# The low parts of two weight slots move from VectorE to GpSimd in the tails behind three layer norms

## The chip, the cores and the metric

One core of one Trainium2 chip. The metric is the device time of one execution of the whole program in microseconds (us), lower is better. Engines: TensorE (PE, its weight loads are PEld), VectorE (DVE), ScalarE (ACT), GpSimd (POOL), SyncE (SP, here only the issuer of DMAs).

## What is computed

A two-layer decoder trunk in float32 for a prompt of 512 tokens and a sample group of 32 tokens, 544 token columns in all. What matters here is the end of each half layer:

```python
for l in range(DEPTH):                      # DEPTH = 2
    mix = mixer(x) @ w_out                  # layer 0: gated MLP + memory attention; layer 1: sparse attention + memory
    x = layer_norm(ALPHA * x + mix, ln1_g[l], ln1_b[l])
    x = layer_norm(ALPHA * x + sq_relu_mlp(x, w_up[l], w_down[l]), ln2_g[l], ln2_b[l])
    ...                                     # after layer 0: x @ w_kv_shared
```

A layer norm takes mean and variance over the 1024 features of a token.

## The kernel before

Features lie on the 128 partitions, in eight groups (`KD` = 8); tokens lie along the columns, 544 of them (`TOK`), in two halves of 272 (`HALF`). The residual is `resid`, a tile per feature group.

Every float32 matrix product is made of three products of rounded operands: a value is split into a high part (fp32r) and a low part, and hi·hi, hi·lo and lo·hi are added up in PSUM. The weights come in 94 slots of 128 × 2048 values, 1 MB each. A slot passes through two buffers (even and odd slots): SP loads it to `w_raw`, ScalarE rounds it to `w_hi` (`split_hi`, L281), VectorE subtracts to `w_lo` (`split_lo`, L288, through `dve_split`, L298). `hi_ready` and `split_ready` count the slots whose high and low parts are done. TensorE waits for `split_ready` before it uses a slot, ScalarE for the tiles of the slot before last before it writes `w_hi` again, and SP for `split_ready` before it loads into the same `w_raw` again.

Each engine has its own instruction list, written out by hand, and works through it in order; semaphores join them. The four layer norms of the trunk are made by halves of the tokens: `pe_tail`, `act_tail`, `dve_tail` and `pool_tail` (L490 to L630) with j = 0 to 3. TensorE computes the last tiles of the projection for the first half of the tokens, then for the second half. `TAIL` (4, 2, 4, 2) is how many output tiles are cut this way. While the second half's products run, the first half is normed:

- GpSimd adds up the first half's values and squares (`tail_sums`, L404 and L407); TensorE adds them over the partitions (L428); ScalarE copies the mean out (L434).
- GpSimd centres eight feature groups of the half (L582) and then adds up the second half's values and squares (`tail_sums` again, two additions a tile).
- VectorE makes the variance (L443, L446), ScalarE the root (L439), VectorE the reciprocal (L452). Then VectorE makes the low part of the next slot, `nxt` (L619): the first slot behind the norm.
- VectorE scales eight groups (L600), ScalarE adds the bias and rounds to `x_hi` (L544), VectorE makes `x_lo` (L605). In front of the fifth group it adds the remaining tiles of the second half to the residual (L533 or L535).
- VectorE makes the low part of slot `nxt + 1` (L627). ScalarE makes the high parts of both slots in `act_tail`, in front of the norm and behind it.
- The same mean, centring, variance and norm for the second half, then GpSimd adds the bias to `resid` for the first half (L590) and ScalarE for the second (L572).

Behind tail 0 and tail 2 TensorE goes on with the first two slots of the MLP (`first_slots` in `pe_mlp`): slot `nxt` for the first half, group by group as `ln_lo` rises, slot `nxt + 1` for the first half, then both for the second half. Behind tail 1 it goes on with the shared K/V projection (`pe_kv_first`). Tail 3 has no next slot (`next_slot` gives None).

Of the kernel before, what the change touches and what calls it, by code (L numbers as in the profile page):

```python
# [19 lines left out]
F32 = mybir.dt.float32  # L20
# [3 lines left out]
ALU = mybir.AluOpType  # L24
# [117 lines left out]
def build(nc, w, o, scratch):  # L142
    with ExitStack() as ctx:
        base = [(nc.sbuf_base + 31) // 32 * 32]

        def sb(name, shape, dt=F32, at=None):
            size = int(np.prod(shape[1:])) * 4
            if at is None:
                at = base[0]
                base[0] += (size + 31) // 32 * 32  # L150
            addr[name] = at
            return nc.alloc_sbuf_tensor_at(name, shape, dt, offset=at)
# [3 lines left out]
        def sem(name):  # L156
            return ctx.enter_context(nc.semaphore(name))
# [8 lines left out]
        w_raw = sb("w_raw", [P, 2, SLOT])  # L166
        w_hi = sb("w_hi", [P, 2, SLOT], F32R)
        w_lo = sb("w_lo", [P, 2, SLOT], F32R)
# [55 lines left out]
        hi_ready = sem("hi_ready")  # L224
        split_ready = sem("split_ready")
# [36 lines left out]
        def out_of(t):  # L262

            n = sum(x == dve_reads[t] for x in dve_reads[:t + 1])
            return (read_dve if dve_reads[t] else read_act), n
# [9 lines left out]
        def slot_k(s):  # L275
            return max(ks.stop for _, ks, _ in slots[s])

        def slot_n(s):
            return slot_k(s) * slots[s][0][2].shape[-1]
# [8 lines left out]
        def split_lo(dve, s1, par, n):  # L288

            dve.wait_ge(hi_ready, s1)  # L290
            nc.vector.tensor_tensor(w_lo[:, par, 0:n], w_raw[:, par, 0:n], w_hi[:, par, 0:n].bitcast(F32),  # L291
                                    ALU.subtract).then_inc(split_ready, 1)
# [5 lines left out]
        def dve_split(dve, s):  # L298
            if s < N_SLOTS:
                split_lo(dve, s + 1, s % 2, slot_n(s))  # L300
# [82 lines left out]
        TAIL = [4, 2, 4, 2]  # L383

        def cols_of(half):
            return slice(half * HALF, (half + 1) * HALF)
# [13 lines left out]
        def pool_sums(pool, src, par, ready, ready_at, ln, step, cols=slice(0, TOK)):  # L400

            pool.wait_ge(ready, ready_at)
            pool.wait_ge(sum1_done, sums_at(ln) + step)
            nc.gpsimd.tensor_tensor(sum1[:, cols], sum1[:, cols], src, ALU.add).then_inc(sum1_done, 1)  # L404
            pool.wait_ge(sq_ready, sum(LN_STEPS[:ln]) + step + 1)
            pool.wait_ge(sum2_done, sums_at(ln) + step)
            nc.gpsimd.tensor_tensor(sum2[:, cols], sum2[:, cols], sq[:, par, cols], ALU.add).then_inc(sum2_done, 1)  # L407
# [33 lines left out]
        def dve_var(dve, n, used, n_feat, cols, banks):  # L441
            dve.wait_ge(mean_ready, n)
            c = dve_chain(nc.vector.tensor_tensor(tmp[:, 1, cols], mean[:, cols], mean[:, cols], ALU.mult))  # L443
            dve.wait_ge(dve_step, c)
            dve.wait_ge(sums_used, used)
            nc.vector.scalar_tensor_tensor(out=tmp[:, 0, cols].rearrange("p (h t) -> p h t", t=HALF), in0=ps[:, banks, 0:HALF],  # L446
                                           scalar=1.0 / n_feat, in1=tmp[:, 1, cols].rearrange("p (h t) -> p h t", t=HALF),
                                           op0=ALU.mult, op1=ALU.subtract).then_inc(var_ready, 1)

        def dve_rstd(dve, n, cols):  # L450
            dve.wait_ge(std_ready, n)
            c = dve_chain(nc.vector.reciprocal(rstd[:, cols], tmp[:, 0, cols]))  # L452
            dve.wait_ge(dve_step, c)
# [3 lines left out]
        def stat_no(j, half):  # L457
            return 2 + 2 * j + half

        def half_no(j, half):  # L460
            return 16 * j + KD * half

        def tail_tiles(j):
            first = [T_OUTA + 4, T_MLP0 + 46, T_OUTB + 4, T_MLP1 + 46][j]
            return [(first + i, KD - TAIL[j] + i) for i in range(TAIL[j])]

        def tail_base(j):
            return sum(TAIL[:j])

        def next_slot(j):  # L470
            return [W_MLP0, W_KV, W_MLP1, None][j]
# [47 lines left out]
        def tail_sums(pool, j, i, half):  # L519
            t, m = tail_tiles(j)[i]  # L520
            ready = out_of(t) if half else (tail_read, tail_base(j) + i + 1)
            step = KD - TAIL[j] + half * TAIL[j] + i
            pool_sums(pool, resid[:, m, cols_of(half)], step % 2, *ready, j + 1, step, cols_of(half))

        def tail_add(dve, j, i, half):
            t, m = tail_tiles(j)[i]
            r, out = resid[:, m, cols_of(half)], ps[:, tail_bank(j, i, half), 0:HALF]
            if half:
                dve.wait_ge(tile_done, t + 1)
            else:  # L530
                dve.wait_ge(tail_done, tail_base(j) + i + 1)
            if TAIL[j] == 4:
                ins = nc.vector.scalar_tensor_tensor(out=r, in0=r, scalar=ALPHA, in1=out, op0=ALU.mult, op1=ALU.add)  # L533
            else:
                ins = nc.vector.tensor_tensor(r, r, out, ALU.add)  # L535
            ins.then_inc(read_dve if half else tail_read, 1)

        def ln_used(j, half):
            return sums_used_by(j + 1) + 2 * half
# [7 lines left out]
        def act_tail(act, j):  # L547
# [20 lines left out]
            if j < 3:  # L568
                for m in range(KD):
                    act.wait_ge(ln_lo, half_no(j, 1) + m + 1)  # L570
                    r = resid[:, m, cols_of(1)]
                    nc.scalar.activation(r, r, ACT.Identity, bias=lnp[:, 16 * j + 8 + m:16 * j + 9 + m]).then_inc(ln_whole, 1)  # L572

        def pool_tail(pool, j):
            per = TAIL[j] // 2
            for i in range(TAIL[j]):
                tail_sums(pool, j, i, 0)
            for half in range(2):
                pool.wait_ge(mean_ready, stat_no(j, half))
                for m in range(KD):  # L580
                    r = resid[:, m, cols_of(half)]
                    nc.gpsimd.tensor_tensor(r, r, mean[:, cols_of(half)], ALU.subtract).then_inc(centred, 1)  # L582
                if half == 0:
                    for i in range(TAIL[j]):
                        tail_sums(pool, j, i, 1)
            if j < 3:
                for m in range(KD):
                    pool.wait_ge(ln_lo, half_no(j, 0) + m + 1)
                    r = resid[:, m, cols_of(0)]
                    nc.gpsimd.tensor_scalar(r, r, lnp[:, 16 * j + 8 + m:16 * j + 9 + m], None, ALU.add).then_inc(ln_whole, 1)  # L590
# [17 lines left out]
                                                   op1=ALU.subtract).then_inc(ln_lo, 1)  # L608

        def dve_tail(dve, j):  # L610
            per, nxt = TAIL[j] // 2, next_slot(j)
            for i in range(TAIL[j]):
                tail_add(dve, j, i, 0)
            dve_var(dve, stat_no(j, 0), ln_used(j, 0) + 2, D, cols_of(0), slice(6, 7))
            for i in range(per):
                tail_add(dve, j, i, 1)
            dve_rstd(dve, stat_no(j, 0), cols_of(0))
            if nxt is not None:
                dve_split(dve, nxt)  # L619

            def last_adds():
                for i in range(per, 2 * per):
                    tail_add(dve, j, i, 1)

            dve_norm(dve, j, 0, last_adds)
            if nxt is not None:
                dve_split(dve, nxt + 1)  # L627
            dve_var(dve, stat_no(j, 1), ln_used(j, 1) + 2, D, cols_of(1), slice(7, 8))
            dve_rstd(dve, stat_no(j, 1), cols_of(1))
            dve_norm(dve, j, 1)  # L630
# [1142 lines left out]
        def pool_out(pool, l):  # L1773
            t0 = T_OUTA if l == 0 else T_OUTB
            pool_clear_sums(pool, 2 * l + 1)
            for m in range(4):
                pool_sums(pool, resid[:, m, :], m % 2, *out_of(t0 + m), 2 * l + 1, m)
            pool_tail(pool, 2 * l)
# [797 lines left out]
        @block.gpsimd  # L2576
        def _(pool):
            pool_stage0(pool)
            pool_stage1(pool)
            pool_stage2(pool)  # L2580
            pool_out(pool, 0)
            pool_mlp(pool, 0)
            pool_tail(pool, 1)
            pool_stage3(pool)
            pool_stage4(pool)
            pool_out(pool, 1)
            pool_mlp(pool, 1)
            pool_tail(pool, 3)
# [74 lines left out]
```

## Time and profile before

| | |
|---|---|
| median of 3 runs | 2064.4 us (2063.8 to 2072.15) |
| profiled execution, device time | 2067.08 us |
| its span in the trace | 2065.3 us |
| mean granted clock of TensorE | 0.934 |
| busy: PE / DVE / ACT / POOL | 1827.3 / 725.9 / 642.2 / 458.3 us |

The profile is of one execution. Starts are in us from the span's start. A row of the timeline is start, duration, engine, line of the kernel, operation, output and inputs, shape, how many instructions in a row are merged (x3), and in brackets how long the engine stood idle before and what released it. A merged row lasts from the first start to the last end. The tails in question lie at about 480 to 527, 881 to 918 and 1634 to 1681 us.

### The profile page before, as it was taken

What the parts mean: (1) busy time and instruction counts of PE and PEld (TensorE: products, weight loads), DVE (VectorE), ACT (ScalarE), POOL (GpSimd) and SP (SyncE); (2) the same over time, 40 slices, a digit from 0 to 9 for tenths busy, and PEclk for the clock granted to TensorE, in tenths of its full rate; (3) what the DMA queues carried; (4) which work ended last, traced back from release to release, by engine and by line L of the source; (5) the groups of instructions that cost most, each with busy time, mean ns of one, the idle gap of its engine ahead of it and who ended that gap; (6) DMA issues with size and microseconds to landing.
All of it is one profiled execution on the core that took longest, in us unless ns stands there. A gap on an engine that the chain in (4) does not pass through costs nothing.

```text
span 2065.3 us, 30874 instructions
## 1 busy us (share of the span) xinstructions
PE 1827.3 (88%) x12488; PEld 1555.8 (75%) x12488; DVE 725.9 (35%) x1409; ACT 642.2 (31%) x1213; POOL 458.3 (22%) x517
## 2 busy tenths in 40 slices
PE   3999996788999999969997888778888999999997
PEld 2554996378999999959985555434444989999996
DVE  2233415326322232252112342354444453223225
ACT  2232332323421232132222121244444343113312
POOL 0000024427310011251122000032222651001224
PEclk9999998699999999989997888868889999999998
DMA  9221333411232223313206343200000222332221
GB/s 283 108 95 41 115 101 99 146 62 62 82 101 83 82 81 93 91 41 112 80 17 178 150 156 122 62 21 1 11 11 25 78 82 82 84 100 82 82 82 44
DMA packets 147971, 176.94 MB, mean 86 GB/s; under 512 B 6220, under 2 KB 139480, under 8 KB 144888
## 3 DMA queue, kind: packets, MB, share of 16 engines
q1 hardware_dynamic: 138568, 113.24, 18.8%
q0 software_dynamic: 9296, 62.21, 8.5%
q8 instruction: 75, 1.23, 0.2%
q14 instruction: 32, 0.26, 0.0%
HBM read 166.61 MB, written 15.05 MB: 88 GB/s over the span
## 4 chain that ended last, share of the span: by engine, by line
PE 78%; DVE 11%; ACT 3%; issue 3%; SPq 2%; POOL 1%; DMA 1%; DVEq 0%; ACTq 0%; POOLq 0%; PEldq 0%
PE ps L325 39%; PE ps L306 15%; PE ps L1266 4%; PE ps L486 4%; PE ps L963 3%; PE ps L967 3%; DVE resid L600 2%; PE ps L1230 2%; PE ps L1250 2%; DVE arena L947 1%; SPq L882 1%; DVE x_lo L605 1%; PE ps L1259 1%; DVE rstd L452 1%; DVE w_lo L291 1%
## 5 line engine op out<-in xcount | busy, mean ns | idle before, releaser
L325 PE MATMUL ps<-x_hi,w_hi 128*128 128x272 f32 x1248 | 360.8, 289 | 12.2 <-DVEq L241 6.7
L325 PE MATMUL ps<-x_hi,w_lo 128*128 128x272 f32 x1248 | 360.0, 288 | 0.0
L325 PE MATMUL ps<-x_lo,w_hi 128*128 128x272 f32 x1248 | 359.2, 288 | 0.0
L291 DVE TENSOR_TENSOR w_lo<-w_raw,w_hi 128x2048 fp32r<-128x2048 f32 (+1 forms) x94 | 217.0, 2309 | 206.2 <-ACT w_hi L286 206.0
L325 PE MATMUL ps<-h_lo,w_hi 128*128 128x272 f32 x896 | 258.2, 288 | 0.0
L325 PE MATMUL ps<-h_hi,w_hi 128*128 128x272 f32 x896 | 257.8, 288 | 0.0
L325 PE MATMUL ps<-h_hi,w_lo 128*128 128x272 f32 x896 | 257.2, 287 | 0.0
L325 PEld LDWEIGHTS ps<-x_hi,w_hi 128*128 128x128 f32 x1248 | 236.0, 189 | 14.0 <-DVEq L241 7.4
L325 PEld LDWEIGHTS ps<-x_lo,w_hi 128*128 128x128 f32 x1248 | 236.1, 189 | 0.0
L325 PEld LDWEIGHTS ps<-x_hi,w_lo 128*128 128x128 f32 x1248 | 236.0, 189 | 0.0
L286 ACT ACTIVATE w_hi<-w_raw 128x2048 fp32r<-128x2048 f32 (+1 forms) x94 | 177.6, 1891 | 162.2 <-PE ps L325 159.2
L795 POOL TENSOR_TENSOR sq<-tmp 128x544 f32<-128x544 f32 x64 | 74.1, 1159 | 474.7 <-ACT tmp L729 474.5
L325 PEld LDWEIGHTS ps<-h_hi,w_hi 128*128 128x128 f32 x896 | 168.7, 188 | 0.0
L325 PEld LDWEIGHTS ps<-h_lo,w_hi 128*128 128x128 f32 x896 | 168.5, 188 | 0.0
L325 PEld LDWEIGHTS ps<-h_hi,w_lo 128*128 128x128 f32 x896 | 168.3, 188 | 0.0
L762 DVE TENSOR_TENSOR h_lo<-sq,h_hi 128x544 f32 (+1 forms) x64 | 48.0, 752 | 235.3 <-POOL sq L795 235.3
L306 PE MATMUL ps<-w_hi,x_hi 128*128 128x256 f32 (+1 forms) x408 | 115.8, 284 | 16.4 <-ACT arena L1925 16.2
L306 PE MATMUL ps<-w_lo,x_hi 128*128 128x256 f32 (+1 forms) x408 | 114.7, 281 | 0.0
L306 PE MATMUL ps<-w_hi,x_lo 128*128 128x256 f32 (+1 forms) x408 | 114.6, 281 | 0.0
L729 ACT ACTIVATE tmp<-ps 128x544 f32<-128x544 f32 x64 | 39.9, 624 | 214.6 <-PE ps L325 214.5
L947 DVE COPY arena<-ps 64x256 f32<-64x256 f32 (+1 forms) x160 | 61.2, 382 | 97.7 <-PE ps L926 95.0
L1250 PE MATMUL ps<-cst,lnbuf 128*128 128x128 f32 x272 | 57.7, 314 | 37.5 <-DVE walt L1291 20.2
(373 smaller groups left out, 3323.0 us busy)
## 6 DMA issues: line engine op xcount, KB each, us to landing
w_raw<-in_w_up SPq DMA_DIRECT2D x32, 1024.0 KB, 5.4
w_raw<-in_w_down SPq DMA_DIRECT2D x32, 1024.0 KB, 5.7
arena<-in_cache_win_kv POOLq DMA_DIRECT2D x8, 1024.0 KB, 5.1
out_win_s<-in_cache_win_kv SPq DMA_DIRECT2D x8, 1016.0 KB, 15.1
w_raw<-in_w_in_a SPq DMA_DIRECT2D x7, 1024.0 KB, 5.4
w_raw<-in_w_kv_shared SPq DMA_DIRECT2D x6, 1024.0 KB, 5.1
w_raw<-in_w_mem_kv SPq DMA_DIRECT2D x4, 1024.0 KB, 6.8
w_raw<-in_w_out_a SPq DMA_DIRECT2D x4, 1024.0 KB, 4.9
```

Of the source, the lines that this page charges most:

```text
L286: nc.scalar.activation(w_hi[:, par, 0:n], w_raw[:, par, 0:n], ACT.Copy).then_inc(hi_ready, 1)
L291: nc.vector.tensor_tensor(w_lo[:, par, 0:n], w_raw[:, par, 0:n], w_hi[:, par, 0:n].bitcast(F32), ALU.subtract).then_inc(split_ready, 1)
L306: mm = nc.tensor.matmul(out, lhsT, rhs, start=n == 0, stop=n == len(terms) - 1)
L325: mm = nc.tensor.matmul(ps[:, bank + half, 0:HALF], lhsT, rhs, start=k == 0 and x == 0, stop=k == nk - 1 and x == 2)
L486: mm = nc.tensor.matmul(ps[:, bank, 0:HALF], lhsT, rhs, start=k == 0 and x == 0, stop=k == nk - 1 and x == 2)
L762: nc.vector.tensor_tensor(h_lo[:, j, :], sq[:, n:n + 1, :], h_hi[:, j, :].bitcast(F32), ALU.subtract).then_inc(h_lo_ready, 1)
L795: nc.gpsimd.tensor_tensor(sq[:, n, :], tmp[:, n, :], tmp[:, n, :], ALU.mult).then_inc(sq_h_ready, 1)
L947: ins = nc.scalar.activation(to, src, ACT.Copy) if who == "act" else nc.vector.tensor_copy(to, src)
L963: nc.tensor.matmul(out, wts[:, s, c, :], src[:, c, s, :], start=s == 0, stop=False, skip_group_check=True)
L967: mm = nc.tensor.matmul(out1, wts[:, 8 + s, c, :], nxt, start=False, stop=s == 7, skip_group_check=True)
L1250: mm = nc.tensor.transpose(ps[:, 6 + ev % 2, c:c + P], att["p"][:, v % 5, c:c + P], ident)
L1266: mm = nc.tensor.matmul(out, j["v"](c), pt[:, c, :], start=j["first"] and c == 0, stop=j["last"] and c == chunks - 1)
```

## The change

In the three tails that have a next slot, the subtractions that make `w_lo` of slots `nxt` and `nxt + 1` go from VectorE's list to GpSimd's. On GpSimd the first stands between the first half's centring and the second half's sums, the second between these sums and the second half's centring. A new function `pool_split` waits for `hi_ready` and signals `split_ready` as VectorE's did. Six instructions of 128 × 2048 values move; everything else stays.

```diff
+        def pool_split(pool, s):
+            pool.wait_ge(hi_ready, s + 1)
+            par, n = s % 2, slot_n(s)
+            nc.gpsimd.tensor_tensor(w_lo[:, par, 0:n], w_raw[:, par, 0:n], w_hi[:, par, 0:n].bitcast(F32),
+                                    ALU.subtract).then_inc(split_ready, 1)
+
         def pool_tail(pool, j):
-            per = TAIL[j] // 2
+            per, nxt = TAIL[j] // 2, next_slot(j)
             for i in range(TAIL[j]):
                 tail_sums(pool, j, i, 0)
             for half in range(2):
@@
                     nc.gpsimd.tensor_tensor(r, r, mean[:, cols_of(half)], ALU.subtract).then_inc(centred, 1)
                 if half == 0:
+                    if nxt is not None:
+                        pool_split(pool, nxt)
                     for i in range(TAIL[j]):
                         tail_sums(pool, j, i, 1)
+                    if nxt is not None:
+                        pool_split(pool, nxt + 1)
@@
         def dve_tail(dve, j):
-            per, nxt = TAIL[j] // 2, next_slot(j)
+            per = TAIL[j] // 2
@@
             dve_rstd(dve, stat_no(j, 0), cols_of(0))
-            if nxt is not None:
-                dve_split(dve, nxt)
@@
             dve_norm(dve, j, 0, last_adds)
-            if nxt is not None:
-                dve_split(dve, nxt + 1)
             dve_var(dve, stat_no(j, 1), ln_used(j, 1) + 2, D, cols_of(1), slice(7, 8))
```

## Rows read from the trace of the kernel before

**Rows 1.** The page, part 4: the chain that ended last, by engine.

```profile
PE 78%; DVE 11%; ACT 3%; issue 3%; SPq 2%; POOL 1%; DMA 1%; DVEq 0%; ACTq 0%; POOLq 0%; PEldq 0%
```

**Rows 2.** Chain in order of time, first tail: start us, us, what.

```profile
488.29 2.65 DVE w_lo L291
490.94 1.75 DVE resid L600 x3
...
493.92 0.70 DVE resid L533 x2
...
497.27 0.92 DVE x_lo L605
...
498.60 0.41 DVE x_lo L605
...
499.89 1.91 ACT w_hi L286
...
504.03 1.02 DVE tmp L443
...
508.00 2.78 DVE resid L600 x3
...
524.18 2.30 DVE w_lo L291
```

**Rows 3.** Timeline of GpSimd, 466 to 529 us.

```profile
466.46 1.37 POOL L404 TENSOR_TENSOR sum<-sum,resid 128x544 f32<-128x544 f32 x1 [3.30 <-DVE resid L1768]
467.78 1.37 POOL L407 TENSOR_TENSOR sum<-sum,sq 128x544 f32<-128x544 f32 x1
471.72 0.78 POOL L404 TENSOR_TENSOR sum<-sum,resid 128x272 f32<-128x272 f32 x1 [2.57 <-DVE resid L533]
472.46 0.78 POOL L407 TENSOR_TENSOR sum<-sum,sq 128x272 f32<-128x272 f32 x1
...
480.44 6.15 POOL L582 TENSOR_TENSOR resid<-resid,mean 128x272 f32<-128x272 f32 x8 [0.77 <-ACT mean L434]
...
488.75 2.81 POOL L407 TENSOR_TENSOR sum<-sum,sq 128x272 f32<-128x272 f32 x1
...
502.24 8.24 POOL L582 TENSOR_TENSOR resid<-resid,mean 128x272 f32<-128x272 f32 x8 [4.34 <-ACT mean L434]
...
524.82 3.66 POOL L795 TENSOR_TENSOR sq<-tmp 128x544 f32<-128x544 f32 x2 [1.48 <-ACT tmp L729]
```

**Rows 4.** Timeline of ScalarE, first tail.

```profile
486.27 1.90 ACT L286 ACTIVATE w_hi<-w_raw 128x2048 fp32r<-128x2048 f32 x1
...
501.79 0.37 ACT L434 ACTIVATE mean<-ps 128x272 f32<-128x272 f32 x1
```

**Rows 5.** Timeline of VectorE behind the first tail.

```profile
527.46 2.24 DVE L762 TENSOR_TENSOR h_lo<-sq,h_hi 128x544 fp32r<-128x544 f32 x2 [0.99 <-POOL sq L795]
```

**Rows 6.** Timeline of TensorE, first tail.

```profile
494.67 0.40 PE L691 MATMUL ps<-x_hi,w_hi 128*128 128x272 f32 x1 [3.58 <-DVE resid L533]
...
504.17 0.39 PE L486 MATMUL ps<-x_hi,w_hi 128*128 128x272 f32 x1 [0.75 <-DVE w_lo L291]
```

**Rows 7.** Busy time in two stretches of the first tail.

```profile
core 0: us, PE busy (x) PEld busy (x) DVE busy (x) ACT busy (x) POOL busy (x), PEclk, DMA share, GB/s
494.70:498.40 3.70, 3.70 (x17) 3.70 (x18) 3.70 (x5) 1.43 (x4) 3.19 (x4) 0.54 0.30 101
504.20:511.40 7.20, 6.24 (x48) 6.02 (x48) 6.54 (x8) 2.09 (x4) 7.20 (x9) 1.00 0.45 146
```

**Rows 8.** Chain in order of time, second tail.

```profile
887.49 2.80 DVE w_lo L291
...
897.99 1.91 ACT w_hi L286
...
906.08 2.65 DVE resid L600 x3
```

**Rows 9.** Chain in order of time, third tail.

```profile
1642.44 2.79 DVE w_lo L291
```

**Rows 10.** The page, part 6: DMA issues, KB each, us to landing.

```profile
w_raw<-in_w_up SPq DMA_DIRECT2D x32, 1024.0 KB, 5.4
```

## The prediction

> **What bounds the kernel now.** I read the page's chain first: TensorE carries 78% of it, VectorE 11% [rows 1]. TensorE matters only where it stands still, and the change touches three such places, the tails behind three layer norms. So I went to the chain in order of time across the first tail [rows 2]. There VectorE is late, almost alone: from 488.29 to the last operation of the second half's norm it makes the first split (2.65 us), eight column groups of norm 0, waits for ScalarE's high part of the second slot, makes that split, then variance, reciprocal and norm 1. TensorE waits for it: 3.58 us in front of 494.67 and 0.75 us in front of 504.17 [rows 6], and the slot that it takes up next is ready only when VectorE's split of 524.18 ends at 526.48 [rows 2]. Of these 38 us in this tail the two splits are about 4.9 us of VectorE time. That is what can be won; what GpSimd does meanwhile decides whether it is.
>
> **How the two engines stand to each other.** Three readings, all of one kind.
> (a) GpSimd's addition at 488.75 took 2.81 us where its neighbours of the same shape take about 0.74; VectorE's split ran from 488.29 to 490.94, and the addition ended 0.6 us behind it [rows 2, 3].
> (b) The other way round: of the variance chain, the 272-column multiply at 504.03, an operation with two SBUF inputs, took 1.02 us, while the norm operations without a neighbour take 0.41 (498.60) and those with GpSimd adding beside them 0.92 (497.27) [rows 2].
> (c) With 544 columns: GpSimd's two squarings from 524.82 last 3.66 us. VectorE's split holds until 526.47, so each takes about 1.0 us behind it. VectorE's two operations at 527.46 last 2.24 us, of which the second squaring covers the first 1.0 [rows 2, 3, 5].
> So one engine waits out the other's whole instruction and they alternate. The change puts a 2048-column GpSimd instruction in front of VectorE's norm.
> The Trainium skill, SBUF — State Buffer, section "Who interferes with whom", states just this for a VectorE operation with two SBUF inputs against a GpSimd one that reads SBUF: the second to start is blocked until the first has finished. By that rule the trace agrees up to 544 columns; no row has a GpSimd one of 2048 against VectorE, and the rule speaks against the change.
>
> **Price of a split on GpSimd.** No row has it. Start to start, an addition of 544 columns takes 467.78 − 466.46 = 1.32 us and one of 272 columns 472.46 − 471.72 = 0.74 us [rows 3]. The slope is 0.58 us per 272 columns, the fixed part 0.16: 0.16 + 2048 × 0.58/272 = 4.53, I take 4.55 us. Bounds: the squarings, which read one tile twice, need 1.0 us for 544 columns once the path is free, and 2048/544 of that is 3.8; 272-column pieces at full price, 0.74 × 7.53, give 5.57. The value is nearest the two-input rows, so 4.55.
> The Trainium skill, GPSIMD Engine Reference, section 3.1, gives 4497 ns for this shape; by it the sum below would be 0.3 us lower over all three tails.
>
> **The change part by part, first tail.**
> 1. First split. GpSimd's centring ends at 480.44 + 6.15 = 486.59 [rows 3], ScalarE's high part at 486.27 + 1.90 = 488.17 [rows 4]. Allow 0.07 for the start (GpSimd's first centring at 502.24 stood that far behind the mean, 501.79 + 0.38) [rows 3, 4]: 488.24, just ahead of VectorE's first norm operation, now free at 488.29. GpSimd holds until 492.79; VectorE had been at its norm at 490.94. Cost +1.85. If VectorE slips one operation in, it has one fewer left behind: no difference.
> 2. What is queued behind the new wait on GpSimd: eight additions of the second half's sums. Four had run (or all but run) under reciprocal and split; only the last met the norm. Now four operands are ready at 492.79, and all four alternate with norm 0: three more meetings, each 0.92 − 0.41 = 0.51 [rows 2]: +1.53. The last adds on VectorE (493.92 before) come 3.38 us later, and TensorE with them. The sums end 3.4 us later too, but ScalarE asks for their mean only behind its own second high part, which has moved as far: no extra.
> 3. Second split. ScalarE's high part ended at 499.89 + 1.91 = 501.80 and norm 1 began at 508.00, 6.20 later [rows 2]. Now: 0.07, 4.55 on GpSimd, then VectorE's multiply, which is blocked until then, 0.41, and from its end to the norm as before 508.00 − 505.05 = 2.95: together 7.98. Cost +1.78. The variance could have hidden under the split on GpSimd if the multiply had not two SBUF inputs.
> 4. Second centring, queued behind that split. It starts at the multiply's end; VectorE's norm follows 2.95 later where it was 3.9 behind (504.1 to 508.0), so one more centring is still to come and meets it: +0.51. It is otherwise done in time: 0.74 per column against two VectorE operations.
> Sum of the first tail: 1.85 + 1.53 + 1.78 + 0.51 = 5.67 us.
> VectorE's two own splits, 2.65 and about 2.2 us, are taken out in these differences already; nothing further is to be subtracted.
> **Second tail** (TAIL is 2): VectorE's split ran 887.49 to 890.29 [rows 8]; GpSimd is free and the high part there at about 887.45, so it holds until 892.0: +1.71. Two additions ready instead of four, one meeting more: +0.51. Norm 1 began at 906.08, 6.18 behind the high part's end 899.90 [rows 8], so again +1.80, and +0.51. Sum 4.53.
> **Third tail**, as the first: split 1642.44 to 1645.23, GpSimd now to 1646.94: +1.71; +1.53 +1.78 +0.51 [rows 9]. Sum 5.53.
> **What costs nothing.** SP loads the slot after next once a split is done: now at 492.8 and 509.8, 1.85 and 5.7 us later. A load takes 5.4 us [rows 10], and ScalarE wants the first one for the split that ends in front of 524.18, 24 us after it would land. TensorE: the second slot's half tiles start at 509.8 and need 6.2 us for 48 matmuls at granted clock 1.00 [rows 7], to 516.0; norm 1 releases its last column at about 517.8 + 5.7 = 523.5 (16 operations from 508.00: three in 2.78, the others 0.41 to 0.65), so TensorE waits for VectorE there, as before. GpSimd's bias additions after the centring end near 524, before it is asked for squares at 526.
> Behind each norm the chain goes on through ScalarE and TensorE without slack, so the tails add: 5.67 + 4.53 + 5.53 = 15.7 us. The profiled execution took 2067.1 (span 2065.3), 2.7 above the median; the sum goes on either: span about 2081, median 2064.4 + 15.7 = **2080.1 us**.
>
> **Rivals.**
> A. GpSimd's long instruction does not hold VectorE; only the short ones do (chance 0.07). Not slower: the first split vanishes from VectorE's path. Norm 0 has 16 operations: before, four met an addition (4 × 0.92 + 12 × 0.41 + 0.70 for the adds = 9.3 us from 490.94, end 500.2). Now from 488.29 eight run free up to 492.8 and eight meet the eight additions, 7.4 us: end 500.2 again. Second split 501.9 to 506.4, first centred column 507.2, 0.8 ahead of 508.00, but eight centrings meet norm 1 instead of three, +2.5: +1.7 at the norm's end where all eight meet, −0.8 where no more do than before: 2062 to 2070, about 2067. It decides wherever VectorE's norm starts while the split runs. Against it: readings (a) to (c); for it, that they stop at 544 columns.
> B. GpSimd gives the path back between pieces of its long instruction (0.10). Then split and norm alternate, 0.92 for VectorE's 0.41: from 488.29 about 15 of norm 0's 16 operations meet a piece or an addition, 15 × 0.92 + 0.41 + 0.70 = 14.9, end 503.2, +2.9 where the forecast has +3.4. Second split to about 509.3 with variance done beside it, first centred column 510.1, +2.1, and eight centrings meet the norm instead of three, up to +2.5: about +4.2 a tail, 2077.
> C. TensorE's clock (0.05). After 3.58 us of idling its granted clock was 0.54 of 2.4 GHz, the level of 1.2, for 3.7 us [rows 6, 7]. Now it idles 7 us in front of norm 0 and up to 3 us in front of the second split. One spell as long as before costs 1.75 us and hides (516.0 becomes 517.8). Were all 96 matmuls behind the second split at the low level, 17 in 3.7 us, they would end at 509.8 + 21 = 531, 7 us later than norm 1 allows: up to +14 in two tails, half of it likelier: 2087.
> D. The split on GpSimd is cheap or dear: at 3.8 the six of them give −4.5 (2075.6), at 5.57 +6.1 (2086.2). That is inside the forecast.
>
> **How the numbers follow.** Forecast 0.78, with its own range 2075.5 to 2086.5; A 0.07, B 0.10, C 0.05. The range leaves A and the far end of C out: 2073 to 2087. A measurement of this kernel tells 0.5%, 10.3 us, from no change. Slower than 2074.7: forecast but for its low edge (0.04), most of B, and C: 0.87. Same: A but for a rest, the low edges of forecast and B: 0.11. Faster: what is left of A, 0.02.
>
> **What would show it.** In the changed profile: two long GpSimd rows per tail of some 4.6 us; a norm operation of VectorE of 4.5 to 5 us beside the first, and the multiply of the variance of 4 us or more beside the second; TensorE's first matmul of each tail 3 us later. Wrong would be: these operations short beside a long GpSimd row (A), a GpSimd row of over 6 us with VectorE operations of 0.9 beside it (B), or TensorE busy at half clock up to the end of the tail (C).

## The result and the profile after

The changed kernel took 2085.15 us (median of 5 runs, 2079.55 to 2088.03), the kernel before beside it 2065.56 (5 runs). The ratio is 1.0084, 95% interval 1.006 to 1.0108: slower by 12 to 22 us. Forecast was 2080.1, range 2073 to 2087. Timed a second time it was 1.0092 (1.0065 to 1.0118).

The page of the changed kernel says little by itself: TensorE works 1829 us as before, its share of the chain falls by one point and VectorE's rises by one.

```profile
PE 1829.0 (88%) x12488; PEld 1559.2 (75%) x12488; DVE 739.1 (35%) x1403; ACT 641.9 (31%) x1213; POOL 475.7 (23%) x523
PE 77%; DVE 12%; ACT 3%; issue 3%; SPq 2%; POOL 1%; DMA 1%; DVEq 0%; ACTq 0%; POOLq 0%; PEldq 0%
```

VectorE has six instructions fewer (1403 for 1409) and is busy 13 us longer: the time for which GpSimd's instruction holds a VectorE operation is counted as that operation's own, as the lines below show. GpSimd's timeline in the first tail, which answers to rows 3:

```profile
479.65 6.15 POOL L588 TENSOR_TENSOR resid<-resid,mean 128x272 f32<-128x272 f32 x8 [0.78 <-ACT mean L434]
487.39 4.55 POOL L577 TENSOR_TENSOR w_lo<-w_raw,w_hi 128x2048 fp32r<-128x2048 f32 x1 [1.60 <-ACT w_hi L286]
491.90 0.97 POOL L404 TENSOR_TENSOR sum<-sum,resid 128x272 f32<-128x272 f32 x1
...
504.27 4.54 POOL L577 TENSOR_TENSOR w_lo<-w_raw,w_hi 128x2048 fp32r<-128x2048 f32 x1 [3.98 <-ACT w_hi L286]
508.77 6.71 POOL L588 TENSOR_TENSOR resid<-resid,mean 128x272 f32<-128x272 f32 x8
515.46 8.45 POOL L600 TENSOR_SCALAR resid<-resid,lnp 128x272 f32<-128x272 f32 x8
...
525.12 2.81 POOL L801 TENSOR_TENSOR sq<-tmp 128x544 f32<-128x544 f32 x2 [0.22 <-ACT tmp L735]
```

And the chain in order of time in the same tail, which answers to rows 2:

```profile
485.55 1.86 DVE rstd L452
487.41 0.02 issue
487.44 6.65 DVE resid L610 x3
494.08 0.92 DVE x_lo L615
...
504.59 4.53 DVE tmp L443
...
512.06 2.79 DVE resid L610 x3
...
531.20 28.87 PE ps L325 x230
```

Read the two side by side. Three norm operations, 1.2 us of work by the 0.41 of rows 2, take 6.65 us, and GpSimd's split fills 487.39 to 491.94 of it. The multiply of the variance takes 4.53 us and ends 0.3 us behind the second split (509.12 and 508.81). In the second and third tail the first norm operations take the same:

```profile
892.08 6.65 DVE resid L610 x3
```

```profile
1655.03 6.64 DVE resid L610 x3
```

TensorE, which answers to rows 6, idles 3.3 us longer in front of norm 0 and 2.1 us longer in front of the second slot:

```profile
497.07 0.59 PE L697 MATMUL ps<-x_hi,w_hi 128*128 128x272 f32 x1 [6.89 <-DVE resid L533]
508.86 0.39 PE L486 MATMUL ps<-x_hi,w_hi 128*128 128x272 f32 x1 [2.83 <-POOL w_lo L577]
```

**A yardstick.** Executions differ by several us in stretches that no edit touches, so I measure a tail by itself: from the start of the first half's reciprocal (L452) to the first matmul of the block behind it (in the second tail, where two groups of 48 matmuls still follow on the norm, to the first matmul behind these, at 932.25 in the kernel before). For the kernel before, the ends of the first tail are these two lines of its chain:

```profile
486.40 1.86 DVE rstd L452
...
526.62 168.22 PE ps L325 x1344
```

All lengths below are in us, from one profiled execution each; the last columns are the timed comparison with the kernel before on the same chip, the difference being ratio times its median.

| kernel | tail 1 | tail 2 | tail 3 | sum, against before | timed ratio (95%) | timed difference |
|---|---|---|---|---|---|---|
| before | 40.2 | 46.6 | 40.3 | 127.2 | | |
| before again | 40.2 | 46.8 | 40.6 | 127.5, +0.3 | 1.0010 (0.9994 to 1.0025) | +2 |
| the change | 45.7 | 51.2 | 45.6 | 142.5, +15.3 | 1.0084 (1.0060 to 1.0108) | +17 |
| the change again | 45.6 | 51.3 | 45.6 | 142.5, +15.3 | 1.0092 (1.0065 to 1.0118) | +19 |
| first split only | 43.5 | 48.7 | 43.5 | 135.7, +8.5 | 1.0053 (1.0035 to 1.0071) | +11 |
| second split only | 42.4 | 48.7 | 42.5 | 133.6, +6.4 | 1.0057 (1.0041 to 1.0072) | +12 |
| eight pieces | 46.1 | 50.0 | 46.1 | 142.1, +15.0 | 1.0069 (1.0056 to 1.0082) | +14 |
| half the columns | 41.3 | 47.5 | 41.3 | 130.1, +2.9 | 1.0024 (1.0010 to 1.0037) | +5 |
| fills for splits | 42.4 | 45.9 | 42.4 | 130.7, +3.5 | 1.0050 (1.0029 to 1.0070) | +10 |
| change, square on ScalarE | 46.1 | 49.6 | 46.1 | 141.7, +14.5 | 1.0100 (1.0074 to 1.0126) | +21 |
| before, square on ScalarE | 39.5 | 46.8 | 39.7 | 125.9, −1.3 | 0.9985 (0.9971 to 0.9998) | −3 |
| before, relieved | 37.3 | 42.6 | 37.6 | 117.6, −9.6 | 0.9941 (0.9928 to 0.9953) | −12 |
| change, relieved | 43.5 | 46.5 | 42.5 | 132.5, +5.3 | 1.0023 (1.0013 to 1.0033) | +5 |

### The profile page after: what moved, and what is told of

Read it like the earlier page. It is cut to its first block, busy times and chain, and to the rows that moved or that the text cites. A ratio compares the mean times of both kernels' runs of the same rounds, so it can differ in the third digit from the quotient of the medians.

```text
span 2084.4 us, 30874 instructions
## 1 busy us (share of the span) xinstructions
PE 1829.0 (88%) x12488; PEld 1559.2 (75%) x12488; DVE 739.1 (35%) x1403; ACT 641.9 (31%) x1213; POOL 475.7 (23%) x523
## 4 chain that ended last, share of the span: by engine, by line
PE 77%; DVE 12%; ACT 3%; issue 3%; SPq 2%; POOL 1%; DMA 1%; DVEq 0%; ACTq 0%; POOLq 0%; PEldq 0%
PE ps L325 39%; PE ps L306 15%; PE ps L1272 4%; PE ps L486 4%; PE ps L969 3%; PE ps L973 3%; DVE resid L610 3%; PE ps L1236 2%; PE ps L1256 2%; DVE arena L953 1%; SPq L888 1%; DVE x_lo L615 1%; PE ps L1265 1%; DVE rstd L452 1%; PE ps L932 1%
## 5 line engine op out<-in xcount | busy, mean ns | idle before, releaser
L291 DVE TENSOR_TENSOR w_lo<-w_raw,w_hi 128x2048 fp32r<-128x2048 f32 (+1 forms) x88 | 201.8, 2295 | 202.7 <-ACT w_hi L286 202.6
L306 PEld LDWEIGHTS ps<-w_hi,x_hi 128*128 128x128 f32 x408 | 77.8, 191 | 19.0 <-issue 18.6
```

What stands on the lines that cost most here:

```text
L306: mm = nc.tensor.matmul(out, lhsT, rhs, start=n == 0, stop=n == len(terms) - 1)
```

## The experiments

My theory: an instruction of GpSimd that reads SBUF keeps VectorE's operations with two SBUF inputs out for its whole length, and the reverse. (I call what the two share here the path; the traces show who waits for whom, not the wires.) The rival: nobody is kept out; the low part just arrives later, or GpSimd's list is in another order.

### Each split alone

The first-only kernel leaves `pool_split(pool, nxt)` on GpSimd and gives the second back to VectorE; the second-only kernel the reverse.

```diff
-                    if nxt is not None:
-                        pool_split(pool, nxt + 1)
...
             dve_norm(dve, j, 0, last_adds)
+            if nxt is not None:
+                dve.wait_ge(split_ready, nxt + 1)
+                dve_split(dve, nxt + 1)
```

> Only the first split of each of the three tails is made by GpSimd, the second one by VectorE again. Theory 1 (a GpSimd instruction of 2048 columns keeps VectorE's two-input norm operations out for its whole 4.55 us, and the additions behind it then meet the norm): three tails cost 3.4 + 2.2 + 3.2 = 8.8 us over the kernel before, one norm operation of about 5 us beside each long GpSimd row. Rival (no hold; the change costs only where TensorE waits for the low part itself): TensorE waits for the adds here and not for the low part, so 0 to 8 us less than before, and all norm operations under 1.1 us.

> Only the second split of each of the three tails is made by GpSimd, the first one by VectorE again. Theory 1: the multiply of the variance is held for about 4.5 us, norm 1 starts 1.8 us later in relation to ScalarE's high part, one more centring meets it: 2.3 us a tail, 6.9 us over the kernel before. With the first-split run the two costs should add up to the cost of the whole change, 15.7. Rival (no hold): variance is done beside the split, norm 1 waits for the centring only; TensorE's wait for the second slot rises from 0.8 to 3 us but is hidden behind norm 1: 0 to 3 us over before in all.

Measured: tails +8.5 (expected 8.8) and +6.4 (6.9). They add up to 14.9, and the whole change costs 15.3. In the second-only kernel GpSimd's split and VectorE's multiply:

```profile
500.59 4.52 POOL L577 TENSOR_TENSOR w_lo<-w_raw,w_hi 128x2048 fp32r<-128x2048 f32 x1 [3.98 <-ACT w_hi L286]
```

```profile
500.92 4.50 DVE L443 TENSOR_TENSOR tmp<-mean 128x272 f32<-128x272 f32 x1 [1.53 <-ACT mean L434]
```

The split began 0.33 us before the multiply, and the multiply ended 0.3 us behind it. The rival's 0 to 3 us is out. The timed differences, 11 and 12 us, are above the tails' sums, and for the second-only kernel the tails' 6.4 lies below the interval; more on that below.

### Half the columns

```diff
-            nc.gpsimd.tensor_tensor(w_lo[:, par, 0:n], w_raw[:, par, 0:n], w_hi[:, par, 0:n].bitcast(F32),
+            nc.gpsimd.tensor_tensor(w_lo[:, par, 0:n // 2], w_raw[:, par, 0:n // 2], w_hi[:, par, 0:n // 2].bitcast(F32),
```

> The whole change, but GpSimd makes only the first 1024 of 2048 columns of each of the six low parts; the other half of these low parts is left out. Theory 1: each long row falls from 4.55 to 2.35 us (0.16 + 1024 x 0.00213), and as every one of them stands in the chain whole, six times 2.2 = 13.2 us come off: 2 to 5 us over the kernel before. Rival (the cost is in the meetings of short operations behind the split and in the order of GpSimd's list, not in the split's length): under 4 us come off.

Measured: the tails fall by 12.4 us, to +2.9 over before. GpSimd's and VectorE's lines:

```profile
488.59 2.39 POOL L577 TENSOR_TENSOR w_lo<-w_raw,w_hi 128x1024 fp32r<-128x1024 f32 x1 [1.60 <-ACT w_hi L286]
```

```profile
488.63 4.49 DVE L610 SCALAR_TENSOR_TENSOR resid<-resid,lnp,rstd 128x272 f32<-128x272 f32 x3
```

The split is 2.16 us shorter (2.39 for 4.55) and so are the three norm operations (4.49 for 6.65). Six times 2.16 is 13.0: nearly each microsecond of GpSimd's instruction stood in the chain.

### The same length without reading

```diff
-            nc.gpsimd.tensor_tensor(w_lo[:, par, 0:n], w_raw[:, par, 0:n], w_hi[:, par, 0:n].bitcast(F32),
-                                    ALU.subtract).then_inc(split_ready, 1)
+            lo = w_lo[:, par, 0:n].bitcast(F32)
+            for x in range(2):
+                nc.gpsimd.memset(lo, 0.0).then_inc(filled, 1)
+                fills[0] += 1
+                pool.wait_ge(filled, fills[0])
+            nc.gpsimd.memset(lo[:, 0:n // 2], 0.0).then_inc(split_ready, 1)
```

> The whole change, but in place of each subtraction GpSimd fills the low part with zeros, three fills of some 4.7 us together (1.82 + 1.82 + 0.95): as long as the split, in the same place of the list, but without reading SBUF; the low parts of these six slots are left out. Theory 1 (it is GpSimd's reading that keeps VectorE's two-input operations out): norm 0 starts at once (three norm operations in 1.3 us), the multiply of the variance takes 0.44, and what is left is rival A of the prediction, norm operations that meet all additions and all centrings: about +1 a tail, 1 to 5 us over the kernel before. Rival (any GpSimd instruction of that length, or the later low part itself, holds VectorE or TensorE): as the whole change, 15 to 19 over.

Measured: tails +3.5. GpSimd's fills and, beside them, VectorE's first norm operations:

```profile
491.31 3.69 POOL L580 MEMSET w_lo<- 128x2048 f32 x2 [1.61 <-ACT w_hi L286]
495.06 0.95 POOL L583 MEMSET w_lo<- 128x1024 f32 x1
```

```profile
491.38 1.33 DVE L615 SCALAR_TENSOR_TENSOR resid<-resid,lnp,rstd 128x272 f32<-128x272 f32 x3
...
500.29 0.76 DVE L620 SCALAR_TENSOR_TENSOR x_lo<-resid,lnp,x_hi 128x272 fp32r<-128x272 f32 x1 [3.06 <-ACT x_hi L545]
...
504.72 0.44 DVE L443 TENSOR_TENSOR tmp<-mean 128x272 f32<-128x272 f32 x1 [1.02 <-ACT mean L434]
```

1.33 us for three operations where the change needs 6.65, and 0.44 us for the multiply where it needs 4.53, with GpSimd occupied just as long. It is the reading that keeps VectorE out. This kernel is also rival A of the prediction made real, and it is still no gain. VectorE runs ahead and then idles 3.06 us: ScalarE's squares for the second half's sums stand in its list in front of `x_hi`, they need the `sq` buffers back, and GpSimd frees these only with the additions behind its long instruction. So the second high part starts only 0.56 us sooner behind the reciprocal than in the kernel before (12.93 for 13.49), and norm 1 ends 0.4 us later (its last scaling 30.11 us behind the reciprocal for 29.68). The rest of the first tail's +2.2 us comes behind the norm: GpSimd is asked for the MLP's squares while it still has its own list to finish, with no idle time in front of them (0.63 us in the kernel before). A second chain of waits leads through GpSimd's list even where nobody is kept out.

### Pieces

```diff
+            for c in range(0, n, 256):
+                part = slice(c, c + 256)
+                ins = nc.gpsimd.tensor_tensor(w_lo[:, par, part], w_raw[:, par, part], w_hi[:, par, part].bitcast(F32),
+                                              ALU.subtract)
+            ins.then_inc(split_ready, 1)
```

> The whole change, but each GpSimd split made as eight instructions of 256 columns. Theory 1 as an account of occupied time (either engine works or waits, whatever the length of the pieces): no VectorE row over 1.1 us in the tails, the multiply of the variance among them, but each piece meets a norm operation at about 0.9 us a pair; eight centrings meet norm 1 instead of four. Some 3 us a tail at the first split and 2.5 to 3 us at the second: 17 us over before, within 3 us of the whole change. Rival (the length of the hold is what costs: one long instruction in front of a chain of short ones): pieces give most of it back, 0 to 6 us over before.

Measured: tails +15.0 (17 expected), timed +14. The long rows are gone, the time is not. GpSimd:

```profile
489.23 6.74 POOL L579 TENSOR_TENSOR w_lo<-w_raw,w_hi 128x256 fp32r<-128x256 f32 x8 [1.62 <-ACT w_hi L286]
```

VectorE beside it, and at the second split:

```profile
492.86 0.96 DVE L613 SCALAR_TENSOR_TENSOR resid<-resid,lnp,rstd 128x272 f32<-128x272 f32 x1
...
505.28 0.70 DVE L443 TENSOR_TENSOR tmp<-mean 128x272 f32<-128x272 f32 x1 [1.02 <-ACT mean L434]
...
511.52 2.80 DVE L613 SCALAR_TENSOR_TENSOR resid<-resid,lnp,rstd 128x272 f32<-128x272 f32 x3 [2.62 <-POOL resid L591]
```

The multiply slips in between two pieces (0.70 us) and the reciprocal is done 2.62 us before norm 1 can start, but norm 1 now waits for the centring that stands behind the pieces. It starts 2.4 us sooner behind the reciprocal of the first half than in the change (24.14 for 26.51 us), then meets seven centrings instead of four and its last scaling ends only 1.2 us sooner (33.86 for 35.11). What is left of that is lost in the first and third tail, which are 0.5 us longer than in the change, because GpSimd's own list is the last thing there, as in the kernel with fills. In the second tail, where it is not, the pieces save 1.2 us. So cutting the instruction mostly deals the same time out differently.

### The variance without a second SBUF input

`dve_var` squares the mean, two reads of SBUF. ScalarE can write the square from the sums in PSUM:

```diff
+            nc.scalar.activation(tmp[:, 1, cols].rearrange("p (h t) -> p h t", t=HALF), ps[:, banks, 0:HALF], ACT.Square,
+                                 scale=1.0 / n_feat).then_inc(mean_sq, 1)
...
-            dve.wait_ge(mean_ready, n)
-            c = dve_chain(nc.vector.tensor_tensor(tmp[:, 1, cols], mean[:, cols], mean[:, cols], ALU.mult))
-            dve.wait_ge(dve_step, c)
+            dve.wait_ge(mean_sq, n)
```

> The whole change, and the square of the mean made by ScalarE from PSUM (0.4 us) instead of VectorE's multiply of two SBUF tiles; what is left of the variance has one SBUF input. Theory 1: variance, root and reciprocal run at their own speed beside GpSimd's second split (0.45, 0.53, 1.86 us), norm 1 then waits for the first centred column, about 2.4 us earlier than with the change; but it meets seven centrings instead of four (+1.5): 1 us less a tail, and in the tail without a split 1 us from the multiply: 3 to 5 us less than the change. Rival (no hold, order alone): 0.

> The kernel before with the square of the mean made by ScalarE. Theory 1: in front of norm 1 the multiply took 1.02 us, 0.6 of it waiting for a centring; both go, 1.0 us in each of four tails: 4 us under the kernel before. Rival (ScalarE's extra 0.4 us takes its place): 0 to 2.

In the changed kernel, GpSimd's second split and VectorE's operations beside it, both with one SBUF input:

```profile
505.29 4.56 POOL L578 TENSOR_TENSOR w_lo<-w_raw,w_hi 128x2048 fp32r<-128x2048 f32 x1 [3.97 <-ACT w_hi L286]
509.81 7.09 POOL L589 TENSOR_TENSOR resid<-resid,mean 128x272 f32<-128x272 f32 x8
516.88 8.21 POOL L601 TENSOR_SCALAR resid<-resid,lnp 128x272 f32<-128x272 f32 x8
```

```profile
505.90 0.44 DVE L447 SCALAR_TENSOR_TENSOR tmp<-ps,tmp 128x272 f32<-128x272 f32 x1 [1.81 <-ACT tmp L437]
506.94 1.85 DVE L453 RECIPROCAL rstd<-tmp 128x272 f32<-128x272 f32 x1 [0.59 <-ACT tmp L442]
```

0.44 and 1.85 us, their own speed, inside a GpSimd instruction of 4.56. Who is kept out is a matter of operands. The time is another matter: the expected 3 to 5 us did not come. The second tail gained 1.6 us, the first and third lost 0.4. There GpSimd's list had become the last thing: split, eight centrings of which seven meet norm 1 (7.09), eight bias additions (8.21), two fills, then the squares that the MLP needs. In the change that list was 0.22 us from being late (the bracket at 525.12 above).

In the kernel before the square brought 0.7 us in the first and third tail where I had counted 1.0, and nothing in the second; 4 us in four tails were expected, and 1.3 in three tails (3 us timed) came: in the first, norm 1 starts 1.3 us earlier (20.28 us behind the reciprocal for 21.60) and then meets more of GpSimd's operations. In the second tail TensorE starts again 0.65 us earlier too, but its first 48 matmuls behind the long idling take 8.19 us for 7.43, and the gain is gone:

```profile
918.29 7.43 PE ps L306 x48
```

```profile
916.95 8.19 PE ps L306 x48
```

The first line is of the kernel before, the second of this one, both from the chain. The granted clock of the first 4 us was 0.59 in the one and 0.50 in the other. Over all profiled runs these 48 matmuls took 7.25 to 8.29 us, so a length of the second tail can differ by up to 0.9 us from the kernel before for this alone.

### Relief for both kernels

The bias additions (L590 on GpSimd, L572 on ScalarE) are needed only by the first residual addition of the MLP, which in the kernel before starts at 610.76 where ScalarE's bias additions end at 519.94, some 90 us earlier; in the second tail they are needed later still, at 1601.72. I moved them, together with the square:

```diff
+                    if first:
+                        act_bias(act, 2 * l)
...
+                    if first:
+                        pool_bias(pool, 2 * l)
...
+            act_bias(act, 1)
...
+            pool_bias(pool, 1)
```

The first two stand behind the first round of `up` in `act_mlp` and `pool_mlp`, the others in `act_stage3` behind the first ten products and in `pool_stage3` at the start. GpSimd's additions also wait for the second half's norm now, where they waited for the first half's.

> The kernel before once more, timed against itself: how far a median and a profile lie from another without any edit. The three tails should last 40.2, 46.6 and 40.3 us again within 0.1, as they did twice for the change; the stretches in front of the first tail and between second and third may differ by 3 us or so.

> The kernel before with the square of the mean on ScalarE, and the bias additions of GpSimd (L590) and ScalarE (L572) taken out of norm 1: they come behind the first round of the MLP's first products, or in the K/V projection. The same reading as theory 1: GpSimd's bias additions meet eight of VectorE's x_lo operations at 0.65 instead of 0.41, 1.9 us a tail; ScalarE's stand 1.3 us (second tail 3.3) in front of its next products; the square 0.7 in two tails. Together 3.9 + 5.1 + 3.9 = 13 us under the kernel before. If GpSimd's operations next to the norm cost nothing, 4 to 6 under.

> The same relief applied to the changed kernel, so that neither the multiply is held nor GpSimd's own list is the last thing in the tail (with the square alone it was in two of three tails). Theory 1: the splits on GpSimd still cost as much as they take from VectorE or more: norm 0 held 4.5 us, second split 4.55 in front of a centring which norm 1 needs, all eight centrings meeting it: 12 to 16 us over c_calm, about as long as the kernel before. Rival (the change was bad only for the full lists of its neighbours): within 5 us of c_calm.

Measured: the relieved kernel before is 9.6 us shorter in the tails and 0.9941 (0.9928 to 0.9953) in time, 2058.5 us at the median beside 2068.7. It beats both kernels. VectorE in its second norm:

```profile
509.95 0.49 DVE L608 SCALAR_TENSOR_TENSOR x_lo<-resid,lnp,x_hi 128x272 fp32r<-128x272 f32 x1
510.36 0.49 DVE L603 SCALAR_TENSOR_TENSOR resid<-resid,lnp,rstd 128x272 f32<-128x272 f32 x1
510.77 0.49 DVE L608 SCALAR_TENSOR_TENSOR x_lo<-resid,lnp,x_hi 128x272 fp32r<-128x272 f32 x1
```

Start to start 0.41 us each; with the bias additions beside them one of each pair took 0.65. I had expected 13 us. The shortfall is some 1 us in each of the three tails, and I had not looked what is late next: in the first, ScalarE, free of its bias, waits 2.11 us for TensorE's last products of norm 1. In the second, GpSimd's bias additions at the start of `pool_stage3` still run beside the end of norm 1: three of its operations take 0.65 us again.

With the same relief the change costs 15.0 us in the tails again (132.5 against 117.6; 12 to 16 expected), and 17 us in time. So it is not the crowded list of its neighbours that makes it slow, though that list was the next limit. The change with relief is 5.3 us longer in the tails than the plain kernel before; I had expected about the same.

### What stays open

Outside the tails executions differ without an edit: the kernel before, profiled a second time, was 7.5 us longer in its span and 0.3 us longer in its tails (0.2 of it in the third, where I had expected 0.1 at most). 2.4 us of it lay in front of the first tail and 3.4 us between the second and the third, where the change too had been 3.4 and 3.7 us longer; for its second profile I had expected less than 2 there. The change with the square on ScalarE, splits on GpSimd and all, was 0.1 us shorter in that stretch than the kernel before, and the one with relief 0.5 us longer. So I take the 3 us for chance; no run singles out what makes them. What I can't explain is that the timed differences lie above the tails' sums in most rows of the table, and that in four rows the tails' sum lies outside the timed interval: the second-only kernel (8.5 to 14.9 us against 6.4), the fills (6.0 to 14.5 against 3.5), the change with the square on ScalarE (15.3 to 26.1 against 14.5) and, just, the relieved kernel before (9.7 to 14.9 shorter against 9.6).

## Why the prediction was right, point by point

- **Price of the split.** 4.55 us was taken; six instructions measured 4.53 to 4.56, and 1024 columns 2.39 where the slope gives 2.35.
- **First split and the meetings behind it.** Predicted +1.85 and +1.53 in the first tail. GpSimd's split ended 6.39 us behind the reciprocal's start (491.94) where VectorE's had ended 4.54 behind it: +1.85. TensorE's first matmul behind the reciprocal's start moved from 8.27 to 11.52 us: +3.25 for 3.38.
- **Second split.** Predicted +1.78, together +5.16 up to norm 1. It moved from 21.60 to 26.51 us behind the reciprocal: +4.91.
- **The one more centring.** Predicted +0.51; from norm 1 to the end of the tail 18.62 became 19.14, +0.52.
- **Sums.** 5.67, 4.53 and 5.53 were predicted, 5.43, 4.57 and 5.28 measured: 15.3 for 15.7. That the second one fits best is luck: up to norm 1's last scaling it is 4.30, and 0.26 come from the first 48 matmuls behind it (7.69 us for 7.43), for which there was no term.
- **The total.** 2085.15 is 5 us above the forecast. 1.2 us is the median of before, which had moved to 2065.56. The rest lies outside the tails; I had no term for it. The mechanism accounts for the 15.3 us in the tails, of some 17 to 20 in all; that the total still fell into the range is owed to the range's width.
- **Rival A** (the long instruction holds nobody) was wrong about the chip. Its sum, about +1 a tail, lies near the +3.5 that the kernel with fills gave in three, but that is luck in part: the tails gave +2.2, −0.7 and +2.0, and neither ScalarE's wait for the `sq` buffers nor GpSimd's list behind the norm was in its account. At the end of norm 1 in the first tail the fills cost 0.4 us, inside its −0.8 to +1.7.
- **Rival B** (the path is given back in between) did not happen by itself; made by hand, with pieces, it ends norm 1 of the first tail 4.2 us later than before, just its sum, and GpSimd's list makes +5.9 of it.
- **Rival C** (TensorE's clock). Two stretches of the changed kernel:

```profile
497.10:500.80 3.70, 3.70 (x16) 3.70 (x17) 3.70 (x5) 1.43 (x4) 3.19 (x4) 0.50 0.02 4
...
508.90:512.60 3.70, 3.70 (x30) 3.70 (x31) 3.04 (x4) 0.52 (x1) 3.70 (x5) 1.00 0.66 193
```

The last three columns are granted clock, DMA share and GB/s. After 6.89 us of idling the clock was 0.50, the level of 1.2 GHz, in one spell as before (0.54, rows 7), and 0.97 in the 2.8 us behind it; after 2.83 us of idling it was 1.00. The chain of the first tail does not go through these matmuls, so the spell cost nothing more there. The 1.75 us that the prediction gave a spell is a little high by its own rows: at granted clock 0.54 instead of 1.00 for 3.7 us, 1.7 us of full clock are lost.
- **What I called free.** GpSimd's bias additions "end near 524", before the squares are asked for "at 526": they ended at 523.9, two fills follow, the squares were asked for at 525.1, and the gap was 0.22 us (525.12). That was right by less than I said, and it is why the square on ScalarE brought nothing.

## What to carry to other kernels

Before work goes from VectorE to GpSimd, look at what VectorE does at that moment: if its operations read two SBUF tiles and GpSimd's does too, the two did not run side by side in any row here: the work takes GpSimd's time (here 4.55 us for 2.29) and all of it stands in VectorE's way. Cutting it into pieces gained 0.3 us of 15.3. Another operand source (PSUM, ScalarE) does set VectorE free, but by itself it gained only 0.7 us, because GpSimd's list was the next limit. Another moment for the split was not tried. And if two engines meet in a critical stretch, first ask which of the operations can wait: here bias additions that nobody needed for 90 us had cost some 8 us in three tails (9.6 less the 1.3 of the square).

## What the runs showed of the hardware that I had not expected

- GpSimd's fills held up none of VectorE's operations: three two-input operations in 1.33 us beside two fills of 3.69 us together, and the multiply in 0.44 us beside the next two. I had readings for additions and squarings only.
- The reciprocal (1.85 us) and an operation with one input in PSUM (0.44 us) keep their time beside a GpSimd instruction of 4.56 us.
- The change's tails repeat within 0.05 us from one execution of the change to the next, those of the kernel before within 0.25, while the whole executions move by 7 us. A length between two events of a trace told differences of half a microsecond that five timed rounds could not.
